# Rows of the rotated pairs by transfers instead of a product, in the attention layer of a two-layer decoder

**Trace summary.** One profiled execution on the slowest core, in us unless ns is written; L12 is line 12 of the kernel. 1 busy time (PEld: TensorE's weight loads), 2 busy tenths in 40 slices (PEclk: granted clock), 3 DMA queues, 4 the chain that ended last, 5 costly groups with the idle time before them and its releaser, 6 DMA issues.

```text
span 3183.0 us, 57077 instructions; the slowest of 8 cores (3163.6 to 3183.0 us)
## 1 busy us (share of the span) xinstructions
PE 3015.0 (95%) x14584; PEld 1336.3 (42%) x14584; DVE 2057.9 (65%) x3012; ACT 1957.6 (62%) x3965; POOL 1485.9 (47%) x1764
## 2 busy tenths in 40 slices
PE   5688899999999999999999999999999999999999
PEld 1233344444444444444444444444444444444444
DVE  5575377586684876848758483847658484847464
ACT  4566268284682865828648475766767585766642
POOL 5857648266373563744715243332525253442432
PEclk8798999999999999999999999999999999999999
DMA  7698976776767667666664544445454544444434
GB/s 248 200 281 270 307 243 204 235 236 204 244 221 236 229 204 236 210 220 222 197 216 143 172 152 150 167 148 168 152 169 146 186 142 152 163 153 140 154 129 154
DMA packets 224363, 620.98 MB, mean 195 GB/s; under 512 B 26032, under 2 KB 39216, under 8 KB 224048
## 3 DMA queue, kind: packets, MB, share of 16 engines
q1 hardware_dynamic: 205616, 550.21, 53.8%
q10 hardware_dynamic: 18432, 67.12, 6.0%
HBM read 530.98 MB, written 86.25 MB: 194 GB/s over the span
## 4 chain that ended last, share of the span: by engine, by line
PE 72%; ACT 7%; issue 7%; DVE 5%; DMA 4%; POOL 4%; SPq 0%; ACTq 0%; DVEq 0%; POOLq 0%
PE psum L925 32%; PE psum L941 18%; PE psum L905 4%; PE psum L1021 3%; PE psum L951 3%; PE psum L853 3%; PE psum L861 2%; DMA stage<-w_up 2%; DVE agv L1356 2%; ACT L1030 2%; PE psum L881 1%; DVE acc L1305 1%; ACT agv L1173 1%; PE psum L1004 1%; DMA stage<-w_down 1%
## 5 line engine op out<-in xcount | busy, mean ns | idle before, releaser
L925 PE MATMUL psum<-fxn,wup 128*128 128x512 bf16 x6144 | 1387.5, 383 | 37.7 <-POOL wup L1448 18.7
L1356 DVE SCALAR_TENSOR_TENSOR agv<-psum,ffnc,agv 128x511 f32<-128x511 f32 (+1 forms) x1536 | 1052.4, 740 | 282.2 <-ACT tails_f L1177 280.4
L925 PEld LDWEIGHTS psum<-fxn,wup 128*128 128x128 bf16 x6144 | 602.9, 99 | 790.9 <-issue 116.6
L1173 ACT ACTIVATE agv<-psum,ffnc 128x512 f32<-128x512 f32 x768 | 585.5, 780 | 211.1 <-PE psum L925 163.1
L941 PE MATMUL psum<-actb,wd 128*128 128x512 bf16 x3072 | 687.8, 381 | 12.8 <-POOL actb L1524 6.6
L1524 POOL TENSOR_TENSOR actb<-agv 128x512 bf16<-128x512 f32 x384 | 503.4, 1320 | 287.1 <-ACT agv L1188 283.3
L1061 ACT ACTIVATE sq<-h 128x512 bf16<-128x512 f32 x256 | 157.4, 633 | 522.8 <-DVE h L1266 487.4
L1266 DVE TENSOR_TENSOR h<-psum,h 128x512 f32<-128x512 f32 x256 | 176.3, 689 | 452.2 <-PE psum L941 257.5
L941 PEld LDWEIGHTS psum<-actb,wd 128*128 128x128 bf16 x3072 | 296.0, 98 | 377.5 <-issue 38.9
L1510 POOL TENSOR_TENSOR agv<-agv,hal 128x4 f32<-128x4 f32 x288 | 61.9, 215 | 576.0 <-DVE agv L1356 576.0
L1188 ACT ACTIVATE agv<-agv 128x512 f32<-128x512 f32 x384 | 235.5, 633 | 91.0 <-DVE agv L1356 71.1
(11 more groups left out here) (99 smaller groups left out, 3144.7 us busy)
## 6 DMA issues: line engine op xcount, KB each, us to landing
wup<-w_up_b SPq DMA_DIRECT2D x360, 512.0 KB, 4.0
wd<-w_down_b SPq DMA_DIRECT2D x240, 384.0 KB, 3.8
stage<-w_up SPq DMA_DIRECT2D x96, 512.0 KB, 6.6
stage<-w_down SPq DMA_DIRECT2D x64, 384.0 KB, 5.5
lw<-w_in_b SPq DMA_DIRECT2D x77, 256.0 KB, 4.6
lw<-w_gate_b SPq DMA_DIRECT2D x77, 256.0 KB, 4.8
lw<-w_out_b SPq DMA_DIRECT2D x56, 352.0 KB, 5.6
h<-x ACTq DMA_DIRECT2D x32, 512.0 KB, 9.2
```

Of the source, the lines that this page charges most:

```text
L925: i = pe.matmul(bk, w[:, k, g, :], f_xn[:, k, :], start=k == 0, stop=k == KD - 1)
L1173: act.activation(out=acc[:, g, :], in_=ps[b], func=AF.Identity, bias=ffnc[:, l, ch, 3:4], scale=ffnc[:, l, ch, 2:3]).then_inc(facc_full)
L1356: dve.scalar_tensor_tensor(out=acc[:, g, 1 + tap:T], in0=ps[b][:, 0:T - 1 - tap], scalar=ffnc[:, l, ch, 1 - tap:2 - tap], in1=acc[:, g, 1 ...
```

**Old kernel.**

| what | us |
|---|---|
| time, median of 3 executions | 3179.1 |
| lowest, highest of these | 3176.84, 3703.25 |
| the profiled execution's own time | 3184.54 |
| its span, slowest core (3) | 3183.0 |
| spans of the eight cores | 3163.6 to 3183.0 |
| PE busy in the span | 3015.0 (95%) |
| VectorE busy | 2057.9 (65%) |
| ScalarE busy | 1957.6 (62%) |
| GpSimd busy | 1485.9 (47%) |
| PE's share of the chain that ended last | 72% |

**Task.**

```python
def rope_partial(x, positions):          # 16 of the 64 dims of each head are rotated
    half = ROPE_DIM // 2                 # 8
    inv_freq = ROPE_THETA ** (-jnp.arange(0, ROPE_DIM, 2, dtype=jnp.float32) / ROPE_DIM)
    ang = positions.astype(jnp.float32)[..., None] * inv_freq
    cos = jnp.cos(ang)[:, :, None, :]
    sin = jnp.sin(ang)[:, :, None, :]
    xf = x.astype(jnp.float32)
    x1 = xf[..., :half]
    x2 = xf[..., half:ROPE_DIM]
    rot = jnp.concatenate([x1 * cos - x2 * sin, x2 * cos + x1 * sin, xf[..., ROPE_DIM:]], axis=-1)
    return rot.astype(x.dtype)
...
k = rope_partial(rms_norm(k, k_norm), positions)      # 2 key heads
q = rope_partial(rms_norm(q, q_norm), positions)      # 16 query heads
o = banded_sink_attention(q, k, v, sinks)
```

**Change tried.** The product of `rot` on PE is dropped. A new unit `swap` on ScalarE's queue moves, after `qnb` is written, four blocks of 8 rows within SBUF (8 partitions x 512 bf16 each) to one of two new tiles, whose other rows are zero from the start. The sign goes into `St`, which now takes its rows 0 to 7 of each head from a table of negated sines, made once by one more ScalarE instruction. VectorE multiplies the swapped tile, in SBUF, instead of a PSUM bank. A head tile's `swap` waits until the `rot` two before it is done. The places of an attention slot are given anew.

```diff
 A_AT = {
     "rope": [-1.9],
-    "proj": [-1.25, -0.9, -0.5, -0.4, -0.35, 1, 3.25, 3.35, 3.65],
+    "proj": [-1.25, -0.9, -0.5, -0.4, -0.35, 2.25, 3, 3.35, 3.65],
     "vproj": [0.05],
-    "ms": [-0.8, -0.7, -0.3, 1.1, 2.1, 3.1, 3.6, 5.1, 5.6],
-    "rot": [-0.1, 0.9, 0.95, 2.8, 2.85, 3.8, 7.3, 8.55, 9.05],
-    "job": [22, 24.75, 25.1, 27.0, 27.05, 29.0, 29.75, 30.25, 31.0],
-    "oproj": [32.1, 33, 35.0, 36.5, 37.5, 37.5, 37.5, 37.5],
-    "fsq": [33.1, 34.1, 35.0, 36.0, 37.5, 37.55, 39.1, 39.1],
+    "ms": [-0.8, -0.7, -0.3, 1.6, 2.1, 3.1, 3.6, 5.1, 5.6],
+    "swap": [-0.45, 0.3, 0.7, 1.8, 2.65, 3.55, 4.6, 5.8, 6.6],
+    "rot": [-0.4, 1.4, 1.75, 2.9, 3.7, 4.7, 5.7, 7.3, 9.3],
+    "job": [22, 24.75, 25.1, 26.65, 27.1, 28.6, 29.25, 29.8, 30.5],
+    "oproj": [33, 33.1, 36.5, 36.55, 37.4, 37.5, 37.5, 37.5],
+    "fsq": [31.1, 34.1, 35.0, 36.0, 37.5, 37.55, 39.1, 39.1],
...
-    "gelu": [(3.9, (0, 1, 2)), (6.65, (3, 4, 5)), (9.65, (6, 7, 8)), (10.9, (9,)), (11.9, (10,)), (12.9, (11,)), (13.9,
...
+    "gelu": [(4.4, (0, 1, 2)), (7.15, (3, 4, 5)), (10.15, (6, 7, 8)), (10.9, (9,)), (11.9, (10,)), (13.9, (11,)), (13.9,
...
 A_NEXT = {
-    "xload": 1.4,
-    "lsq": [6.05, 6.2, 8.45, 9.05, 10.1, 10.2, 11.2, 12.1],
+    "xload": 3.4,
+    "lsq": [6.05, 6.2, 9.15, 10.2, 10.2, 11.25, 11.45, 11.7],
...
 DOWN_AT = {
...
-    "a": [24.0, 24.2, 24.8, 26.0, 26.5, 27.0, 27.5, 28.1, 29.0, 29.1, 29.1, 29.5, 30.0, 30.5, 32.0, 32.5],
+    "a": [24.0, 24.2, 24.8, 26.0, 26.55, 27.0, 27.5, 27.55, 28.1, 28.6, 29.55, 29.75, 30.0, 30.5, 32.0, 32.5],
...
 STORE_AT = {
...
-    "a": [28.7, 28.75, 33.3, 33.35],
+    "a": [28.7, 33.05, 33.1, 33.15],
...
     def tensor_program(pe):
...
-            elif kind == "rot":
-                _, s, t, n = u
-                b = take(u, u)
-                qb, qn = bank_of[("proj", s, t, n)]
-                pe.wait_ge(bank_free[qb], qn)
-                pe.matmul(ps[b], rt_bf, head_s[n % 5]["qnb"], start=True, stop=True).then_inc(bank_full[b])
...
     def scalar_program(act):
...
+            elif kind == "swap":
+                _, s, t, n = u
+                b, nn = bank_of[("proj", s, t, n)]
+                act.wait_ge(bank_free[b], nn)
+                k = nth[u]
+                if k < 2:
+                    act.wait_ge(rope_set, 4)
+                else:
+                    act.wait_ge(rot_full, k - 1)
+                for row in (0, 64):
+                    for out, src in ((row, row + NF), (row + NF, row)):
+                        act.dma_start(out=swap_s[k % 2][out:out + NF, :],
+                                      in_=head_s[n % 5]["qnb"][src:src + NF, :]).then_inc(swap_in[k % 2], 16)
...
     def vector_program(dve):
...
-                dve.wait_ge(bank_full[b], nn)
-                dve.tensor_tensor(out=hs["qsq"], in0=ps[b], in1=St, op=ALU.mult).then_inc(bank_free[b])
+                k = nth[u]
+                dve.wait_ge(swap_in[k % 2], 64 * (k // 2 + 1))
+                dve.tensor_tensor(out=hs["qsq"], in0=swap_s[k % 2], in1=St, op=ALU.mult).then_inc(head_step)
                 dve.tensor_tensor(out=hs["qnb"], in0=hs["qnb"], in1=Ct, op=ALU.mult).then_inc(head_step)
-                n_hs += 1
-                dve.wait_ge(bank_free[b], nn)
+                n_hs += 2
                 dve.wait_ge(head_step, n_hs)
                 out = Kf[s][t % 2] if n == 0 else qrot[:, n - 1, :]
...
     def sync_program(sp):
...
                 for row in (0, NF, 64, 64 + NF):
                     sp.dma_start(out=Ct[row:row + NF, :], in_=cos_d[:, at:at + T]).then_inc(rope_in, 16)
-                    sp.dma_start(out=St[row:row + NF, :], in_=sin_d[:, at:at + T]).then_inc(rope_in, 16)
+                    table = sin_d if row % 64 else neg_d
+                    sp.dma_start(out=St[row:row + NF, :], in_=table[:, at:at + T]).then_inc(rope_in, 16)
```

More of the change, by code:

```diff
@@ L252 @@
     "fhalo": [-1.1],
-    "gelu": [(3.9, (0, 1, 2)), (6.65, (3, 4, 5)), (9.65, (6, 7, 8)), (10.9, (9,)), (11.9, (10,)), (12.9, (11,)), (13.9,
-             (12,)), (14.9, (13,)), (15.9, (14,)), (16.9, (15,)), (17.9, (16,)), (18.9, (17,)), (19.9, (18,)), (20.9, (19,)),
-             (21.9, (20,)), (23.4, (21,)), (24.4, (22, 23))],
+    "gelu": [(4.4, (0, 1, 2)), (7.15, (3, 4, 5)), (10.15, (6, 7, 8)), (10.9, (9,)), (11.9, (10,)), (13.9, (11,)), (13.9,
+             (12,)), (14.9, (13,)), (15.9, (14,)), (16.9, (15,)), (17.9, (16,)), (18.65, (17,)), (19.55, (18,)), (20.65,
+             (19,)), (21.65, (20,)), (23.15, (21,)), (24.15, (22, 23))],
 }
@@ L281 @@
 A_NEXT = {
-    "xload": 1.4,
-    "lsq": [6.05, 6.2, 8.45, 9.05, 10.1, 10.2, 11.2, 12.1],
+    "xload": 3.4,
+    "lsq": [6.05, 6.2, 9.15, 10.2, 10.2, 11.25, 11.45, 11.7],
     "lnorm": 19.05,
-    "lxn": [23.55, 24.05, 24.55, 25.05, 25.05, 25.55, 26.05, 26.55],
+    "lxn": [23.55, 24.05, 24.3, 25.05, 25.15, 26.05, 26.55, 27.55],
 }
@@ L325, in light_plan @@
         plan += [(at["rope"][0], ("rope", s, t)), (at["vproj"][0], ("vproj", s, t))]
-        for name in ("proj", "ms", "rot"):
+        for name in ("proj", "ms", "swap", "rot"):
             plan += [(at[name][n], (name, s, t, n)) for n in range(NCH)]
@@ L447, in build_program @@
     sin_d = dram_tmp("sin_t", [NF, NSEQ * S], F32)
+    neg_d = dram_tmp("neg_t", [NF, NSEQ * S], F32)
     gains_d = dram_in("gains", [128, 5 * KD])
@@ L518, in build_program @@
     sin_s = buf("sin_s", [PC], F32)
+    neg_s = buf("neg_s", [PC], F32)
     assert place["at"] <= at + NPAIR * T * 2
@@ L552, in build_program @@
         staging()
+    swap_s = [buf(f"swap{i}", [T], BF16) for i in range(2)]
     place["at"] = one
@@ L629, in build_program @@
     head_step = semaphore("head_step")
+    swap_in = [semaphore(f"swap_in{i}") for i in range(2)]
     rot_full = semaphore("rot_full")
@@ L1193, in scalar_program @@
                     act.activation(out=dst, in_=zz, func=AF.Sin, bias=CNPI, scale=TWO_PI).then_inc(sin_full)
+                act.wait_ge(sin_full, 2)
+                act.activation(out=neg_s, in_=sin_s, func=AF.Copy, scale=-1.0).then_inc(sin_full)
             elif kind == "proj":
@@ L1397, in vector_program @@
                 hs = head_s[n % 5]
-                b, nn = bank_of[u]
                 if n == 0:
                     dve.wait_ge(rope_in, 128 * (nth[("rope", s, t)] + 1))
-                dve.wait_ge(bank_full[b], nn)
-                dve.tensor_tensor(out=hs["qsq"], in0=ps[b], in1=St, op=ALU.mult).then_inc(bank_free[b])
+                k = nth[u]
+                dve.wait_ge(swap_in[k % 2], 64 * (k // 2 + 1))
+                dve.tensor_tensor(out=hs["qsq"], in0=swap_s[k % 2], in1=St, op=ALU.mult).then_inc(head_step)
                 dve.tensor_tensor(out=hs["qnb"], in0=hs["qnb"], in1=Ct, op=ALU.mult).then_inc(head_step)
-                n_hs += 1
-                dve.wait_ge(bank_free[b], nn)
+                n_hs += 2
                 dve.wait_ge(head_step, n_hs)
@@ L1432, in gpsimd_program @@
                 pool.memset(St, 0.0).then_inc(rope_set)
+                for tile in swap_s:
+                    pool.memset(tile, 0.0).then_inc(rope_set)
             elif kind == "wc":
@@ L1514, in gpsimd_program @@
                 if nth[u] == 0:
-                    pool.wait_ge(rope_out, 32)
+                    pool.wait_ge(rope_out, 48)
                 for c in cs:
@@ L1623, in sync_program @@
             if u == ("rout", 0, 0, 3):
-                sp.wait_ge(sin_full, 2)
+                sp.wait_ge(sin_full, 3)
                 sp.dma_start(out=sin_d.rearrange("f (c i) -> (f c) i", i=PC), in_=sin_s).then_inc(rope_out, 16)
+                sp.dma_start(out=neg_d.rearrange("f (c i) -> (f c) i", i=PC), in_=neg_s).then_inc(rope_out, 16)
                 sp.dma_start(out=cos_d.rearrange("f (c i) -> (f c) i", i=PC), in_=cos_s).then_inc(rope_out, 16)
@@ L1645, in sync_program @@
                     sp.wait_ge(rope_set, 2)
-                    sp.wait_ge(rope_out, 32)
+                    sp.wait_ge(rope_out, 48)
                 else:
```

**Predicted.** PE was taken to set the pace in the attention slots: 3179.1 us less 27.3 for the dropped products is 3152, and about 10 us lost to ScalarE's lateness makes 3162 us, a gain of 17. The range was 3146 to 3192 us.

**Outcome.** Slower: a run takes 1.3% more time than it did.

The kernel is slower, by 1.3%. Against the kernel before the ratio of the times is 1.0126, 95% interval [1.0111, 1.0142], which on 3179.1 us is 3219 us, 40 us more (35 to 45). The median of its seven executions, 3307.66 us (3214.55 to 3691.95), holds executions in which a die was disturbed; the ratios here leave such executions out on both sides, and where a trace has one disturbed die, its rows are taken from a core of the other. The profiled execution of the changed kernel took 3219.81 us, its span 3218.2 us (core 6).

A forecast was written before the change was run, and what follows sets the result against it.

The forecast's parts named there:

- PE sets the pace in the attention slots, and what leaves it comes off the time: Attention slots: PE busy 175.91 and 177.70 of 180 us; dropping 72 products of 379 ns saves 27.3 us, nearly whole.
- ScalarE has some 14.7 us free at the head of each slot: Slot's first third: ScalarE busy 46.18 us of 63, 2.08 more issuing h, so about 14.7 us free.
- An issue takes 0.42 to 0.52 us, so nine swaps take 15.1 to 18.7 us, and ScalarE overruns by up to 4 us: ScalarE, slot's first third: nine four-issue swaps, 15.1 to 18.7 us, fill slack or pass it by up to 4 us.
- The later places of the GELUs and of the load of h spread that, and PE loses only 1 to 1.5 us of the 3.4 in each slot: Attention slots: later places spread ScalarE's lateness; PE loses 1 to 1.5 us of 3.4 each, about 10 us in all.
- VectorE's work does not grow but for a wait for the landing: VectorE: nothing grows except a wait for the landing where a swap comes late; no size given.
- The strongest way to a slower kernel: ScalarE falls behind by the whole overrun and also stands in its waits: Each slot ScalarE falls 4 us behind, waits another 3 to 4 us, PE stops too: 33 us more, 3212 us.

**Why the prediction was wrong.**

The prediction was a gain of 17 us, 3162 us with 3146 to 3192 as the range; measured were 40 us of loss, 3219 us, outside it and on the other side. Two steps failed together: what an issue costs ScalarE, and how much of ScalarE's lateness reaches PE.

**The main cause.** The change puts 288 issues of transfers on ScalarE's in-order queue, 632 ns each, 182 us in all and 22.8 us in every attention slot, at the head of the slot where ScalarE also has to empty PE's banks. With the transfers taken out and all else left, the kernel took 0.991 of the time before; with transfers of the same shape put back on that queue that moved only zeros to a tile that nobody read, 1.016, against 1.013 for the change. With the same transfers issued by GpSimd it took 1.000, and PE's wait for ScalarE's squares fell from 24.6 to 5.0 us. So neither the data's way through the transfers nor the movement of the bytes is the main cause, and neither are the new places (1.000 by themselves) or ScalarE's waits (0.991 with them and no issues). The waits may make the issues dearer, but not by much: ScalarE stood some 15 us in all ahead of its issues, against 182 us of issues.

**PE sets the pace in the attention slots, and what leaves it comes off the time.** Right. Without product and without transfers the kernel was 28 us faster, against the 27.3 us forecast. But the 27.3 us were right by two errors that cancel, which is luck. 379 ns is how long one product takes by itself; in a row they start every 0.216 us (eight end 1.89 us after the first starts: 1.89 less 0.38, by seven), so 72 of them hold PE for 15.6 us. The rest came from around them: PE's wait for up banks fell from 11.4 to 5.8 us, 5.9 us of idle time ahead of the products themselves went away, and the new places shortened the attention part by 5 us. These terms overlap and are not to be added to the last us.

**ScalarE has some 14.7 us free at the head of each slot.** The run with half of the transfers fits this, though it does not measure it: 11.4 us of issues in each slot cost 1.7 us (14 by eight), the full 22.8 us cost 8.6 us (68 by eight).

**An issue takes 0.42 to 0.52 us, so nine swaps take 15.1 to 18.7 us, and ScalarE overruns by up to 4 us.** This step failed. The two durations were those of other transfers: 8-row loads from memory on SyncE, and half-megabyte loads on ScalarE. The swaps go from SBUF to SBUF and took 0.632 us. The term was mis-sized by 0.11 to 0.21 us, times 36 in each slot, and the overrun is 22.8 less 14.7, or 8.1 us. The Trainium skill, in "Perfetto Trace Analysis", section "DMA Instruction — HWDGE (DVE, Sync)", says that the issuing sequencer is free for its next instruction only at the end of the profiled window. The trace agrees: in the changed kernel one group of four issues ran from 2007.55 to 2010.16 us, and ScalarE's next instruction started at 2010.27 us.

**The later places of the GELUs and of the load of h spread that, and PE loses only 1 to 1.5 us of the 3.4 in each slot.** This step failed too: PE lost 8.6 us in each. The number rested on no row, and it was set below the overrun of up to 4 us that the prediction had itself worked out. It took both errors to turn the forecast. With the short issues, but the overrun of 4 us passed on whole, the sum is 8 times 4, 32 us, less 27 of gain: 3184 us, still inside the range. With the measured issue and the overrun passed on whole it is 65 us less 27, a loss of 38 us, 3217 us.

That this lies 2 us from the measured time is in part luck, for the sum knows nothing of the clock. From the kernel without transfers to the changed one the attention part grew by 70.6 us on the cores compared (core 4 and core 6). PE's waits in it grew from 15.4 to 65.2 us, which is 50, about 6 us in each slot; and PE ran ten stretches in part at 1.2 GHz, which is 17 us, about 2 in each slot. The kernel with half of the transfers had 30.2 us of waits and a granted clock of 1.00. So ScalarE's overrun of 8.1 us reached PE as about 6 us of waits, and these took some of PE's clock with them.

**VectorE's work does not grow but for a wait for the landing.** Right, 10.6 us in all, 8 times.

**The strongest way to a slower kernel: ScalarE falls behind by the whole overrun and also stands in its waits.** That was the mechanism, given 33 us of loss, 3212 us. It came within 7 us of the time, and was outside the stated range. Its parts were off in opposite ways: 4 us of overrun where 8.1 came, 3 to 4 us in waits ahead of the issues where some 2 came in each slot.

**What to carry to other kernels.**

Before moving work from a busy engine to transfers, count the issues for each stage and multiply by the issue time of a transfer of the same kind (here 0.63 us from SBUF to SBUF); busy shares leave that time out. Where the trace has none of that kind, the durations of others are a guess, and the range has to be wide enough for it. Set the product against the issuing engine's idle time in that very stretch: up to it the issues cost little here (14 us for 91 us of issues), beyond it the time grew by about as much as the overrun (68 us for 65), in PE's waits and in a lower clock behind them. Do not count on new places to absorb an overrun without a row that shows it. The queue to issue from is one on which nothing urgent stands behind the transfer's wait: on SyncE's queue, which also loads the weights, the same transfers cost most (a ratio of 1.036), though that engine does no arithmetic.

**What the runs showed of the hardware.**

- The issue of an 8-row transfer of 512 bf16 from SBUF to SBUF took nearly the same on two queues: 632 ns on ScalarE's, 625 ns on SyncE's, and 518 ns on GpSimd's. The 8-row loads of the cosine table from memory took SyncE 0.42 us (median) in the kernel before and 0.30 us in the kernel after, so even one kind of transfer on one queue has no fixed price. Whether the source or something else in the transfer makes the difference was not tried.
- An issue keeps ScalarE from starting only what stands behind it. In the changed kernel an issue ran from 2012.73 to 2013.36 us, and a copy that stood ahead of it in the queue started at 2012.77. Of the 182 us of issues about 130 passed while ScalarE did nothing else (core 6).
- The Trainium skill gives it as a rule in "DMA: Bandwidth & Descriptors", section "Rules for kernel authors", that spreading transfers over the issuing engines only saves sequencer issue time. The runs agree as far as ScalarE goes: taking the issues off its queue and putting them on GpSimd's, at 518 ns each, brought the attention part from 1316 us or more down to 1265 to 1268 us. On SyncE's queue the issues took 625 ns each and the attention part 1373 to 1399 us: there SyncE waited 184 us for VectorE's scaling ahead of the transfers, with the weight loads behind it, and PE waited 106.5 us for weights.
- In the changed kernel PE stood idle for 3.99 us up to 2031.54 us, and the stretch from 2030 to 2035 had a granted clock of 0.66. All ten falls from 2.4 to 1.2 GHz in the attention part of that core came at the end of an idle time of 2.4 to 4.1 us, though not every such idle time had one behind it. In the same part of the kernel before, with no wait of PE for a bank or a square over 0.9 us, and of the kernel with half of the transfers, with none over 1.6 us, it was 1.00 throughout.
